# Modulation and first norm of a transformer layer: two stages merged, the modulation product turned round

**Profile.** How to read it: one execution, slowest core, us unless ns; L and a number is a source line. 1 busy time by engine, 2 the same in 40 slices (tenths; PEclk the granted TensorE clock), 3 DMA queues, 4 the chain that set the end, 5 groups by cost and what they waited for, 6 DMA issues and landing times. The chain is left out here.

```text
span 5208.2 us, 100655 instructions
## 1 busy us (share of the span) xinstructions
PE 4586.8 (88%) x39195; PEld 2923.2 (56%) x39196; DVE 2511.2 (48%) x3125; ACT 1919.6 (37%) x2212; POOL 1076.4 (21%) x1071
## 2 busy tenths in 40 slices
PE   6899999977638799869999999999999999999992
PEld 5455454436637567535665666655655555656561
DVE  3110000039958556545544554666456645544555
ACT  3222121124430212234443443555445544434542
POOL 0000000026620000002222222332222222222223
PEclk8899999988855899879999999999999999999996
DMA  3121121123344533245644564676466756544646
GB/s 124 70 79 73 71 79 65 72 87 88 89 140 162 194 129 121 93 184 167 202 132 132 169 195 132 231 233 220 144 199 233 234 163 199 166 131 123 207 134 240
DMA packets 261438, 768.69 MB, mean 148 GB/s; under 512 B 39936, under 2 KB 125248, under 8 KB 206944
## 3 DMA queue, kind: packets, MB, share of 16 engines
q1 hardware_dynamic: 209536, 599.83, 32.6%
q0 software_dynamic: 49088, 156.00, 11.9%
q10 hardware_dynamic: 2592, 9.44, 0.4%
HBM read 628.06 MB, written 137.13 MB: 147 GB/s over the span
## 5 line engine op out<-in xcount | busy, mean ns | idle before, releaser
L2059 PE MATMUL e_pg<-e_w1a_h,e_xT 128*64 128x512 f16 x5088 | 820.6, 393 | 125.5 <-DVE e_w1b_l L1989 53.7
L2059 PE MATMUL e_po<-e_w2h,e_aT 128*64 128x512 f16 x5088 | 788.2, 380 | 6.8 <-ACT e_aT L1930 6.8
L2059 PE MATMUL e_pg<-e_w1b_h,e_xT 128*64 128x512 f16 x5088 | 787.1, 379 | 4.7 <-DVE e_w1b_l L1989 4.7
L1890 POOL DMA_INDIRECT ffn<-e_out,e_dcur x159 | 321.1, 2020 | 1233.4 <-ACT e_out L1941 974.4
L2059 PEld LDWEIGHTS e_pg<-e_w1a_h,e_xT 128*64 128x64 f16 x5088 | 347.9, 114 | 361.1 <-issue 169.3
L2059 PE MATMUL e_pg<-e_w1a_l,e_xT 128*64 128x512 f16 x2544 | 529.6, 392 | 0.0
L472 PE MATMUL p_acc<-hT_hi,p_wh 128*128 128x512 f16 (+1 forms) x1440 | 516.7, 359 | 13.1 <-DVE p_wl L435 13.1
L473 PE MATMUL p_acc<-hT_lo,p_wh 128*128 128x512 f16 (+1 forms) x1440 | 516.7, 359 | 0.0
L474 PE MATMUL p_acc<-hT_hi,p_wl 128*128 128x512 f16 (+1 forms) x1440 | 516.6, 359 | 0.0
L2059 PE MATMUL e_po<-e_w2l,e_aT 128*64 128x512 f16 x2544 | 513.0, 380 | 0.0
L2059 PE MATMUL e_pg<-e_w1b_l,e_xT 128*64 128x512 f16 x2544 | 512.6, 379 | 0.0
(11 more groups left out here) (304 smaller groups left out, 7466.0 us busy)
## 6 DMA issues: line engine op xcount, KB each, us to landing
e_raw<-w_gate_up SPq DMA_DIRECT2D x256, 1024.0 KB, 7.9
e_raw<-w_down SPq DMA_DIRECT2D x128, 1024.0 KB, 8.5
proj<-p_ob POOLq DMA_DIRECT2D x36, 1152.0 KB, 4.6
p_raw<-w_in SPq DMA_DIRECT2D x36, 512.0 KB, 3.9
g_sg<-proj SPq DMA_DIRECT2D x9, 2048.0 KB, 11.1
o_w<-w_ada SPq DMA_DIRECT2D x8, 2048.0 KB, 8.1
e_bias<-b_gate_up SPq DMA_DIRECT2D x64, 256.0 KB
n_x<-x SPq DMA_DIRECT2D x18, 512.0 KB, 3.9
```

The lines of the kernel that those rows point to most:

```text
L1890: pool.indirect_dma_start(ffn_rows, bass.IndirectOffsetOnAxis(ap=dcur[:], axis=0), out[:], None, compute_op=ALU.add).then_inc(out_done, 16)
L2059: mm = nc.tensor.matmul(to[HALF[h]], stationary(q), w(h), start=on, stop=off)
```

**Starting point.**

| what | value |
|---|---|
| median of three runs | 5209.46 us (5208.76 to 5210.96) |
| the profiled execution: time, span | 5209.84 us, 5208.2 us |
| TensorE matmul busy, whole span | 4586.8 us (88%) |
| VectorE, ScalarE, GpSimd busy | 2511.2 (48%), 1919.6 (37%), 1076.4 us (21%) |
| 0 to 66.6 us: TensorE busy, granted clock | 54.77 us, 1.00 |
| 66.6 to 157.5 us: TensorE, VectorE, ScalarE busy; granted clock | 34.97, 58.47, 65.37 us; 0.61 |
| DMA rate, 3 to 12 us and 66.6 to 157.5 us | 310 and 105 GB/s |
| a 2048 KB block of w_ada, issue to landing | 8.5 us (median) |
| a 512 KB tile of x, issue to landing | 3.9 us (median) |

**Computes.**

```python
mod_ctx = (jax.nn.silu(c_ctx) @ w_ada[l] + b_ada[l])[None, None, :]
mod_lat = (jax.nn.silu(c) @ w_ada[l] + b_ada[l])[:, None, :]
...
shift1, scale1, gate1, shift2, scale2, gate2 = jnp.split(mod, 6, axis=-1)
h = rms_norm(x, norm1) * (1 + scale1) + shift1
q, f_fwd, f_bwd, iv, og, pu, ga, gb = jnp.split(h @ w_in, IN_SPLITS, axis=-1)
```

**Modification.** One stage, `stage_front`, takes the place of the two. The silu of the conditioning vectors is padded with zeros to 32 columns (`sc32`) and is the stationary operand; 512 columns of `w_ada` move over it. The eight k-pieces of a block go in turn to four groups of 32 output partitions, two pieces to each. ScalarE copies the result to SBUF, and four small matmuls against a constant (`pick`, ones at rows p % 32 = 0 and 1) add the four groups and turn the row into columns. All 18 tiles of x have a buffer of their own; two are fetched behind each block of `w_ada` and the other ten at the end. Squares and scaling of the first eight tiles stand between the blocks, those of tiles 8 to 17 in the tile loop. Scaling is in place. The loops are written out.

```diff
+def ada_chunk(nc, pm, sc32, w):
+    for r in range(KD // 4):
+        for j in range(4):
+            k = 4 * r + j
+            mm = nc.tensor.matmul(pm[32 * j:32 * j + 32, 0:CB], sc32[:, k], w[:, k], start=(r == 0), stop=(r == KD // 4 - 1))
+    return mm
+
+def ada_columns(nc, pc, s, pick):
+    for m in range(MB):
+        mm = nc.tensor.matmul(pc[:, 2 * m:2 * m + 2], s[:, bass.ts(m, P)], pick[:], start=True, stop=True)
+    return mm
...
+        x = sb("n_x", [P, NT, D])
+        AHEAD = 2 * NB
+        DVE_PART = KD // 2
...
+                for n in range(NB):
+                    if n >= 2:
+                        sp.wait_ge(ada_r, n - 1)
+                    sp.dma_start(w[:, n % 2], w_v[:, :, n * CB:(n + 1) * CB]).then_inc(w_in[n % 2], 16)
+                    load_x(2 * n)
+                    load_x(2 * n + 1)
+                for t in range(AHEAD, NT):
+                    load_x(t)
...
+                for n in range(NB):
+                    squares(2 * n)
+                    squares(2 * n + 1)
+                    act.wait_ge(ada_r, n + 1)
+                    if n >= 2:
+                        act.wait_ge(cols_r, n - 1)
+                    nc.scalar.copy(srow[:, n % 2], pm[:, n % 2]).then_inc(srow_r, 1)
+                act.wait_ge(ab_r, 1)
+                for t in range(NT):
+                    u, v = t % 2, 0 if t < CTX // P else 1
+                    act.wait_ge(t_r, t + 1)
+                    if t >= 2:
+                        act.wait_ge(lo_r, t - 1)
+                    for j in range(DVE_PART, KD):
+                        nc.scalar.activation(h[:, u, j], pt[:, u, bass.ts(j, P)], ACT.Identity, bias=B1[:, v, j:j + 1],
+                                             scale=A1[:, v, j:j + 1])
+                    act.drain()
+                    if t + AHEAD < NT:
+                        squares(t + AHEAD)
+                    act.wait_ge(h_r, t + 1)
+                    nc.scalar.copy(hi[:, :, bass.ts(t, P)], h[:, u]).then_inc(hi_r, 1)
...
+                for t in range(NT):
+                    u, v = t % 2, 0 if t < CTX // P else 1
+                    dve.wait_ge(t_r, t + 1)
+                    for j in range(DVE_PART):
+                        ins = nc.vector.tensor_scalar(h[:, u, j], pt[:, u, bass.ts(j, P)], A1[:, v, j:j + 1], B1[:, v, j:j + 1],
+                                                      ALU.mult, ALU.add)
+                    ins.then_inc(h_r, 1)
+                    if t + AHEAD < NT:
+                        normed(t + AHEAD)
+                    dve.wait_ge(hi_r, t + 1)
+                    nc.vector.tensor_tensor(lo[:, :, bass.ts(t, P)], h[:, u], hi[:, :, bass.ts(t, P)], ALU.subtract).then_inc(lo_r, 1)
...
+                for n in range(NB):
+                    pe.wait_ge(w_in[n % 2], 16 * (n // 2) + 16)
+                    if n >= 2:
+                        pe.wait_ge(srow_r, n - 1)
+                    ada_chunk(nc, pm[:, n % 2], sc32, w[:, n % 2]).then_inc(ada_r, 1)
+                    if n:
+                        pe.wait_ge(srow_r, n)
+                        ada_columns(nc, pc[:, 2 * MB * (n - 1):2 * MB * n], srow[:, (n - 1) % 2], pick).then_inc(cols_r, 1)
```

More of the change, by code:

```diff
@@ L70, with stage_front @@
 MB = CB // P
-def stage_modulation(nc, io, keep):
+def ada_chunk(nc, pm, sc32, w):
[8 more added lines that the diff above has]
+    return mm
+def stage_front(nc, io, keep):
     with ExitStack() as ctx:
@@ L83, in stage_modulation @@
         sc, b_ada, modc = keep["sc"], keep["b_ada"], keep["modc"]
+        sc32, pick, srow = keep["sc32"], keep["pick"], sb("m_srow", [P, 2, CB])
         n1 = sb("m_n1", [P, KD])
@@ L86, in stage_modulation @@
         lbt = sb("m_lbt", [P, 4, 8])
-        pm = ps("m_pm", [P, 2, 512])
-        small_in, silu_in, w_in = sem("m_small_in"), sem("m_silu"), [sem(f"m_w_in{u}") for u in range(2)]
-        mod_ready, mod_used = sem("m_mod_ready"), sem("m_mod_used")
+        ident = sb("n_ident", [P, P])
+        x = sb("n_x", [P, NT, D])
+        sq = sb("n_sq", [P, D])
+        ss, ms, rstd, mhalf = sb("n_ss", [P, NT]), sb("n_ms", [P, NT]), sb("n_rstd", [P, NT]), sb("n_mhalf", [P, 1])
+        h = sb("n_h", [P, 2, KD, P])
+        pm = ps("m_pm", [P, 2, 512])
+        pc = ps("m_pc", [P, 512])
+        pt = ps("n_pt", [P, 2, D])
+        small_in, id_in, silu_in = sem("m_small_in"), sem("n_id_in"), sem("m_silu")
+        w_in, x_in = [sem(f"m_w_in{u}") for u in range(2)], [sem(f"n_x_in{t}") for t in range(NT)]
+        ada_r, srow_r, cols_r, ab_r = sem("m_ada_r"), sem("m_srow_r"), sem("m_cols_r"), sem("m_ab_r")
         lb_e, lb_m = sem("m_lb_e"), sem("m_lb_m")
+        ss_r, ms_r, rstd_r, xn_r, t_r, h_r, hi_r, lo_r = (sem(f"n_{n}") for n in ("ss_r", "ms_r", "rstd_r", "xn_r", "t_r", "h_r", "hi_r", "lo_r"))
         A1, B1, lb, oml = keep["A1"], keep["B1"], keep["lb"], keep["oml"]
+        hi, lo = keep["hT_hi"], keep["hT_lo"]
         w_v = io["w_ada"].rearrange("(k p) n -> p k n", p=P)
+        AHEAD = 2 * NB
+        DVE_PART = KD // 2
         with nc.Block() as block:
@@ L96, in _, with load_x, squares @@
             def _(sp):
-                for dst, src in ((cc, "cc"), (b_ada, "b_ada_c"), (n1, "norm1_c"), (lbz, "lb_c")):
+                def load_x(t):
+                    sp.dma_start(x[:, t], io["x"][t * P:(t + 1) * P, :]).then_inc(x_in[t], 16)
+                for dst, src in ((cc, "cc"), (b_ada, "b_ada_c"), (n1, "norm1_c"), (lbz, "lb_c"), (pick, "pick")):
                     sp.dma_start(dst[:], io[src]).then_inc(small_in, 16)
[L99 to L103, removed]
+                sp.dma_start(ident[:], io["ident"]).then_inc(id_in, 16)
+                for n in range(NB):
[6 more added lines that the diff above has]
+                    load_x(t)
             @block.scalar
             def _(act):
-                act.wait_ge(small_in, 64)
+                def squares(t):
+                    act.wait_ge(x_in[t], 16)
+                    nc.scalar.activation(sq[:], x[:, t], ACT.Square, accum_out=ss[:, t:t + 1]).then_inc(ss_r, 1)
+                    act.drain()
+                act.wait_ge(small_in, 80)
                 nc.scalar.activation(sc[:], cc[:], ACT.Sigmoid).then_inc(silu_in, 1)
@@ new lines, in _ @@
+            @block.gpsimd
+            def _(pool):
+                nc.gpsimd.memset(mhalf[:], -0.5)
+                pool.drain()
+                for t in range(NT):
+                    pool.wait_ge(ss_r, t + 1)
+                    nc.gpsimd.tensor_scalar(ms[:, t:t + 1], ss[:, t:t + 1], 1.0 / D, EPS, ALU.mult, ALU.add).then_inc(ms_r, 1)
+                    pool.wait_ge(ms_r, t + 1)
+                    nc.gpsimd.tensor_tensor(rstd[:, t:t + 1], ms[:, t:t + 1], mhalf[:], ALU.pow).then_inc(rstd_r, 1)
@@ L128, in _, with normed @@
             @block.vector
             def _(dve):
-                dve.sem_inc(mod_used, 2)
+                def normed(t):
+                    dve.wait_ge(rstd_r, t + 1)
+                    nc.vector.tensor_scalar(x[:, t], x[:, t], rstd[:, t:t + 1], None, ALU.mult).then_inc(xn_r, 1)
+                nc.vector.memset(sc32[:], 0.0)
+                dve.drain()
                 dve.wait_ge(silu_in, 1)
-                nc.vector.tensor_tensor(sc[:], sc[:], cc[:], ALU.mult).then_inc(silu_in, 1)
+                nc.vector.tensor_tensor(sc[:], sc[:], cc[:], ALU.mult)
@@ L134, in _ @@
+                dve.drain()
+                nc.vector.tensor_copy(sc32[:, :, 0:2], sc[:]).then_inc(silu_in, 1)
                 nc.vector.tensor_tensor(lb[:], lbz[:, 0], lbz[:, 1], ALU.max)
@@ L145, in _ @@
                 nc.vector.tensor_scalar(oml[:], lb[:], -1.0, 1.0, ALU.mult, ALU.add)
[L146 to L154, removed]
+                for n in range(NB):
+                    normed(2 * n)
+                    normed(2 * n + 1)
+                dve.wait_ge(cols_r, NB)
+                for v in range(2):
+                    nc.vector.tensor_tensor(modc[:, v, 0:2 * KD], pc[:, 0:4 * KD].rearrange("p (m v) -> p v m", v=2)[:, v],
+                                            b_ada[:, 0:2 * KD], ALU.add)
                 dve.drain()
@@ L160, in _ @@
                 dve.drain()
[L161 to L265, removed]
-                def body(v, i, more=True):
-                    for u in range(2):
-                        dve.wait_ge(t_ready, i * 2 + u + 3)
-                        dve.wait_ge(hi_ready, i * 2 + u + 1)
-                        for j in range(DVE_PART):
-                            ins = nc.vector.tensor_scalar(h[:, u, j], pt[:, u, bass.ts(j, P)], A1[:, v, j:j + 1],
-                                                          B1[:, v, j:j + 1], ALU.mult, ALU.add)
-                        ins.then_inc(h_ready, 1)
-                    if more:
-                        normed(i + 1)
-                    for u in range(2):
-                        dve.wait_ge(hi_ready, i * 2 + u + 3)
-                        nc.vector.tensor_tensor(lo[:, :, bass.ts(i * 2 + u, P)], h[:, u],
```

(49 more changed lines are left out.)

**Effect.** New time over old: 0.9903, so faster.

| | before | after |
|---|---|---|
| median (4 runs each, same chip) | 5209.11 us | 5158.26 us (5154.72 to 5161.52) |
| ratio, 95% interval | | 0.9903 (0.9886 to 0.992), 50.5 us less (42 to 59) |
| profiled execution: time, span | 5209.84, 5208.2 us | 5154.72, 5153.0 us |
| A1 and B1, scale and shift of the first norm, ready (end of the last small sum) | 67.2 us | 43.5 us |
| last hT_lo ends | 156.5 us | 114.2 us |

The kernel is 1% faster. The forecast was 5174 us with a range from 5166 to 5192, so the time lies 8 us under the range.

What follows compares the result with a forecast made beforehand. The fetch of w_ada and x was to pace the new blocks, then the tile loop the rest: 48 + 41 + 31 + 1 = 121 us against 156.5, 35 us less, so 5174 us, range 5166 to 5192.

Steps and rivals of the forecast that it cites:

- The old front: Opening before the change: TensorE's small matmuls from 11.3 to 66 us, only then x is fetched; ends at 156.5 us.
- The term of the product: Modulation product in the new front: 32 matmuls per block, quarters side by side, 8 x 0.835 = 6.7 us per block.
- The sign that quarters overlap: Old front: burst of 24 f32 matmuls in 32-column quarters lasts 0.85 us, about a quarter of its need in a row.
- The term of the fetch: New front: a block and two x tiles, 3.1 MB, need 8 to 10 us; A1 and B1 ready near 48 us.
- The term of the loop: Tile loop of the front: ten tiles at 4.1 us each, 41 us, then the last eight at 3.85 us, 31 us.
- The step that failed: From front to whole program: front ends at 121 us against 156.5, so the time falls 35 us to 5174 us.
- The middle case: Front: a lower granted clock during the sparser matmuls would give back 10 to 20 us.
- The other side: Modulation product: quarters do not overlap for 512-column f32 operands, four blocks take 109 us, time about 5251 us; slower 0.03.

**Why the prediction was wrong.**

**The cause.** The kernel is 50 us faster mainly because its front (modulation and first norm, up to the last store into hT_lo) ends at 114.2 us instead of 156.5 us. Both halves of the change carry that. The product turned round, alone, brought the front's end 32.6 us forward; the early fetch and norm of x, alone, 17.8 us; together 42.3 us, less than the sum of 50.4 us, because x then shares the DMA engines with w_ada, and A1 and B1, the scale and shift that the tile loop needs, come at 43.5 us instead of 35.2 us with the product alone. The remaining 8 us (the interval reaches from none to 17) lie in later stages whose code did not change.

**What was right.** The old front was read rightly: TensorE's 54.8 us of small matmuls, then 89.3 us for x. With the old product put back into the changed kernel, A1 and B1 were ready at 68.3 us, against 67.2 us before. That the fetch and not TensorE would pace the new blocks, that quarters run side by side, and that the tile loop keeps its pieces, all came out.

**The term of the product.** The prediction took 32 matmuls for a block, eight rounds of 0.835 us, 6.7 us. A block has eight matmuls, each recorded as two (64 records in four blocks), and the block took 3.64 us: four rounds of 0.853 us. The count was too high by a factor of four, and the 0.835 us is the price of a record, half a matmul (the group of 72 that it came from holds 36 matmuls), so the two errors partly cancelled. The sign that quarters overlap was misread too: the burst of 24 f32 matmuls has eight each of 32, 64 and 96 columns and uses three of the four quarters. At 0.835 us for 512 columns its 1536 columns would need 2.5 us in a row, so 0.85 us is a third and not a quarter. Little hung on all this, as TensorE waited for the fetch between blocks.

**The term of the fetch.** It was taken at 310 GB/s "and more once under way", from the first 9 us, which hold the start-up of the queue. Full engines moved 401 to 406 GB/s, a block and two tiles in 7.85 us. The fourth block began at 35.3 us instead of 37, and with the shorter product A1 and B1 were ready at 43.5 us, forecast 48. This is 4.5 of the 6.8 us by which the front beat the forecast of 121 us.

**The term of the loop.** Ten tiles were put at 41 us and took 40.4 from A1 and B1 to the end of the tenth cast; the last eight were put at 3.85 us each and took 3.62. A1 and B1 to the end took 70.7 us, forecast 73. h, cast and lo were added with gaps that overlap in the trace: the next h starts before lo's recorded end. This is the other 2.3 us.

**The step that failed.** The forecast let the end of the program move by what the front gains, and put the change in the later stages at nothing without a reason. The front alone, 42 us, would have put the time at 5167 us, just inside the range. The program gained 8 us more; with the 6.8 us of the two terms above this is nearly the whole of the 16 us by which the forecast was off. It is not the new tiles' addresses: with the tiles placed so that later buffers stand where they stood, the time was 5156.5 us, and with the tiles added unused to the old kernel 5206.9 us against 5205.1 us. Added instructions that compute nothing did shift the later stages: with 282 empty semaphore increments in the old kernel's first stage, its front ended 15.8 us later but the whole took only 9 us more, instruction fetches fell from 195 to 182, and the experts' stage from 2827 to 2811 us, near the changed kernel's 2808 us. The other variants, whose later code is the same, ran from 9 us faster to 6 us slower than their fronts explain. Over eight traces, one each of the old kernel, the changed one and six variants, the experts' stage took 2808 to 2817 us with 181 or 182 fetches and 2821 to 2827 us with 185 or 195; kernels with an early and with a late front stand in the first group (114 to 124 and 172 us), those between in the second (139 to 157 us), so a later start does not explain it. The place of the code, with which the number of fetches changes, fits best. That is an ordering from single traces, and runs of one kernel spread by 7 to 17 us: it is not a cause shown. By which fetches, and why the kernel with the early fetch alone, in the second group with 185, lost about 6 us against what its front explains, stays open. TensorE's clock does not explain it: in the experts' stage it stood at the lower level for 144 us before and 139 us after, 5 us that at half speed are worth 2.5 us.

In one place instruction packets coincide with a standstill: in the loop over pairs of experts TensorE stands for 5.4 to 6.9 us at the turn, 14 times both before and after, each time with instruction packets under way. The Trainium skill, "Runtime: NRT & Kernel Launch", section "Instruction fetch mechanics", says it in a sentence: "Branching breaks sequential prefetch." The trace agrees as far as TensorE waits there; but the sum of these waits is 84 us before and 81 us after, so these waits hold at most 3 of the 8 us.

**The clock.** The middle case, a lower granted clock that gives back 10 to 20 us, cost little, though the clock was low: rounds of 0.853 us are the lower of the two levels (1.2 GHz), against 0.43 us in the run without quarters. A block of 3.64 us at the lower level is still shorter than the 7.85 us of the fetch. Only behind the last fetch does it count: the last block and the last columns took 3.64 and 3.57 us, where with the product alone a block took 1.92 us at the higher level and the last columns 2.13 us, mostly at it: an estimated 3 us.

**The other side.** The strongest way to a slower time was that quarters do not overlap, 27 us a block, 5251 us. Even with all pieces of a block on one quarter the kernel took 5161.0 us, against 5202.4 us for the old one in the same rounds: its stream without breaks brought TensorE to the higher level after the fourth record, and 7.05 us a block is again less than the fetch.

**What to carry to other kernels.**

Before a product is sped up, ask which fetch paces it then, and take the DMA rate from a stretch in which the engines are full, not from one that begins with the queue's start. Data that an early stage prefetches shares the queue with that stage's own: here two tiles of x behind each block cost 8.3 us of the 50 us that the two halves gave alone, and still paid. In a kernel with loops over thousands of microseconds, give a forecast of 1% a range for what happens in stages that the change doesn't touch, here from 9 us less to 6 us more.

**What the runs showed of the hardware.**

**The granted clock at the start of a trace.** The profile gives 1.00 for the first 70 us of the kernel before, yet its small matmuls ran at the lower level. The trace's first clock record stands at 79.6 us, so the 1.00 ahead of it is no record. The old product in the kernel before (length, PE busy and count, granted clock, DMA share, GB/s):

```profile
30.00:40.00 10.00, 10.00 (x48) 1.00 0.26 97
```

The same form of matmul in the pooling stage of the same kernel, where the clock is recorded:

```profile
1577.00:1581.00 4.00, 4.00 (x38) 1.00 1.05 417
1583.00:1593.00 10.00, 10.00 (x49) 0.50 0.54 190
```

At 0.50 there are 49 records in 10 us, as in the first stage; at 1.00 there are 38 in 4 us, one each 0.11 us. So 54.8 us of work without a break stayed at 1.2 GHz in the first stage, and in the pooling stage the clock fell while TensorE was busy all the time with these matmuls. It had risen while ten f32 records of 256 and 512 columns ran, from 1571 to 1577 us. The Trainium skill, "TensorE: Matmul & The Clock Gate", section "What's actually happening", says that "the default state is throttled, and activity releases the throttle". The run without quarters, whose records came 0.85 us apart at first and then 0.43 us, agrees; the first stage of the kernel before, busy for 54.8 us at the lower level, does not, and there the measurement decides.

**f32 in quarters.** Four records of 512 f32 columns in four quarters start within 0.05 us of each other, and the next four 0.85 us later. On one quarter, at the same lower level, one record follows another after 0.85 us: four take the time of one.

**The fetch.** From HBM to one core, with no other core at work in the program, 401 to 406 GB/s stood from 10 to 40 us. The Trainium skill, "DMA: Bandwidth & Descriptors", section "Where 436 GB/s comes from", gives about 358 GB/s as the HBM limit of one core, half of what two share, and lets it bind such transfers; here the measurement decides, and the limit did not bind.
